# Decode attention: a ring of six key pages, and the copy of the turned probabilities between ScalarE's two exponentials

## The chip, the cores and the metric

The kernel runs on one core of a Trainium2 chip. The metric is device time in microseconds (us) of one execution. Five engines work side by side, each with its own stream of instructions: TensorE (PE; its weight loads are shown as PEld), VectorE (DVE), ScalarE (ACT), GpSimd (POOL) and SyncE (SP), which here does little but issue DMAs. They meet only at semaphores: an instruction may wait until a counter has reached a value, and raises another when it is done.

## What is computed

One inference step of a trunk of two layers for two groups of requests that share the weights: a prompt of 512 tokens, and eight sample sequences of 8 new tokens each, with 1024 past tokens in a paged cache. The first layer is a gated delta net with a convolutional feed-forward; the second is differential attention with its own feed-forward. Only the second layer's attention matters here:

```python
def diff_attention(q, k, v, q_pos, k_pos, lam):      # 8 heads, 2 score maps of width 64 per head
    s = einsum('bqhd,bkhd->bhqk', q, k) * 64 ** -0.5
    s = where(k_pos <= q_pos, s, -inf)
    p = softmax(s).reshape(B, 8, 2, Lq, Lk)
    a = p[:, :, 0] - lam * p[:, :, 1]
    return einsum('bhqk,bkhe->bqhe', a, v)            # then RMS norm, output weights, feed-forward
```

The prompt attends to its own 512 tokens. Each sample sequence attends to its 8 pages of 128 past tokens (`cache_k[page_table]`, `cache_v[page_table]`; a page of keys and a page of values are 512 KB each) and to its own new tokens.

## The kernel before

The attention stage runs from about 1161 us to 1410 us of the span. It goes in eight **pairs**, numbered 0 to 7: pair p does head p of the prompt, and beside it takes in the past keys of sample sequence p and finishes sequence p-1 (softmax, values, selection). A pair has four **quarters** qt = 0 to 3; a quarter is a block of 128 queries of the prompt against (qt+1) x 128 keys. All engines run the same order, written out by hand.

**TensorE**, in a quarter qt of 1 to 3 (`pair`, in the block of TensorE): `prompt_scores(qt)`, which waits until both exponentials of the quarter before are done (`pex`); two half pages of keys turned (`turn_pages`: 4 transposes for each half page, into one of two PSUM banks, of which ScalarE empties that of the even halves and VectorE that of the odd ones); `turn_probs(qt-1)`, the transposes of the mixed probabilities of the quarter before; two more half pages; `values(qt-1)`, which waits until ScalarE has copied those transposes out of PSUM (`pae`); and then a part of the sequence before: `d_values` for its past pages 0 to 3 in quarter 1 and for pages 4 to 7 and the new tokens in quarter 2, `d_select` in quarter 3. After quarter 3 come `d_scores_mm`, the scores of the sequence whose keys were just turned.

**VectorE** (`p_max`, `k_odd`, `p_mix`, `p_out`): in each quarter the maximum of the scores, two odd halves of keys out of PSUM, the mix of the two maps (it waits for both exponentials), and the output of the quarter before.

**ScalarE** (`pair` in its block, L2435 on): in each quarter `k_even` (an even half of keys out of PSUM), `p_exp` (L2390: two exponentials, one for each map m, of 128 x n scores with n = (qt+1) x 128, each followed by a read of its sum), in quarter 1 `head_log`, then `p_turned(qt-1)` (L2399: the 128 x n copy of the transposed probabilities that `values(qt-1)` waits for), then `k_even` again. In quarter 1 a `head_exp` and in both quarters 1 and 2 four `v_page` follow (L2410): ScalarE reads a page's number into a register, waits until the sequence before is through with that value page (`d_pv`), and issues the load on its own DMA queue. In quarter 2 of pair 7, ScalarE also splits a block of the output weights (`weights(woutB, 0)`).

**SyncE** loads the key pages into a ring `Kr` of `KRING` = 4 slots (`page`, L641 to L645: it reads the page's number, waits until the page four before it has been turned (`k_tr`), issues the load). Before the first page it waits for the end of the stage before. It then issues key pages 0 to 7 of sequence 0, its eight value pages, key pages 0 to 3 of sequence 1, and after that a loop over the pairs issues four pages of sequence p and four of sequence p+1. After the loop it issues the first block of the output weights (L674), then the last four key pages, and a second block when all scores are done (L677).

The masks and tables of the constants `C` (L152) fill 2706 floats of each partition. From the second layer's attention on only the identity and the ones in front are read: GpSimd copies the causal mask and the masks of the new tokens to bf16 tiles (L2683 to L2685, counted by `b_masks`), and the rotary tables are copied away too.

Of the kernel before, what the change touches and what calls it, by code (L numbers as in the profile page):

```python
# [19 lines left out]
ACT = mybir.ActivationFunctionType  # L20
AX = mybir.AxisListType

P = 128
D = 1024
KB = D // P
SEQ = 512
NS = 8
# [14 lines left out]
PAST = 1024  # L42
PAGE = 128
NPG = PAST // PAGE
KRING = 4
EPS = 1e-6
LAM_INIT = 0.8 - 0.6 * 0.7408182206817179
SA = CA - 1 + TS
# [13 lines left out]
C_ID, C_ONE, C_PROMPT, C_SAMPLE = 0, 128, 256, 768  # L62
# [15 lines left out]
O_C = O_RB + T  # L78
# [8 lines left out]
def yoco_step(nc, io):  # L87
# [7 lines left out]
    with ctx:  # L95
# [14 lines left out]
        PS = ctx.enter_context(nc.psum_tensor("PS", [P, 8, 512], F32))  # L110
# [4 lines left out]
        def shaped(v, shape):  # L115
            if len(shape) == 2:
                v = v.rearrange("p (a b) -> p a b", a=shape[0])
            if len(shape) == 3:
                v = v.rearrange("p (a b c) -> p a b c", a=shape[0], b=shape[1])
            return v  # L120

        def size(shape):
            n = 1
            for s in shape:
                n *= s
            return n

        def at(off, *shape):
            n = size(shape)
            return shaped(place(off, n, F32), shape)  # L130
# [26 lines left out]
        def small(*shape):  # L157
            v = at(sm[0], *shape)
            n = 1
            for s in shape:  # L160
                n *= s
            sm[0] += n
            assert sm[0] <= O_S
            return v
# [31 lines left out]
        nmx, lsum, rl, cmix = small(4, 2), small(4, 2), small(4, 2), small(4)  # L196
# [34 lines left out]
        o = oz + H * T  # L231
# [27 lines left out]
        o = O_R  # L259
# [16 lines left out]
        def kv_scale(n, j):  # L276
# [3 lines left out]
        o = O_R  # L280
# [2 lines left out]
        QT = at(o, H, T); OT = at(o, H, T); ol = at_r(o, H, T)  # L283
        o += H * T
        oh, oh_f = at_r(o, H, T), as_f(o, H, T)
        Kr = at(o, KRING, D)
        tok = [at(o, 512), at(o + 512, 512)]
        ra, rbb = at(o + 1024, 512), at(o + 1536, 512)
        cosr, sinr = at(o + 2048, NT + 1, 64), at(o + 2368, NT + 1, 64)
# [3 lines left out]
        o = O_NT  # L293
        KT = at(o, H, PAST); o += H * PAST
        Vr = at(o, NPG, D); o += NPG * D
        Pm = [at(o + n * 1024, 2, 512) for n in range(2)]; o += 2048
# [29 lines left out]
        ld_kp = [sem(f"ld_kp{n}") for n in range(NPG)]  # L326
# [29 lines left out]
        b_masks, o_sqP, o_hi, o_loD, o_loP, o_samp = (sem(n) for n in (  # L356
            "b_masks", "o_sqP", "o_hi", "o_loD", "o_loP", "o_samp"))
# [8 lines left out]
        psc, pmx, pex, pam, pat, pae, ppv, poe = (sem(n) for n in (  # L366
            "psc", "pmx", "pex", "pam", "pat", "pae", "ppv", "poe"))
        k_tr, k_evD, k_evA, d_q, d_sc, d_mx, d_ex, d_pt, d_pe, d_pv, d_o, d_ov, d_sel = (sem(n) for n in (
            "k_tr", "k_evD", "k_evA", "d_q", "d_sc", "d_mx", "d_ex", "d_pt", "d_pe", "d_pv", "d_o", "d_ov", "d_sel"))

        K_BANK = (3, 7)
# [104 lines left out]
        def _(sp):  # L476
# [164 lines left out]
            def page(cache, slot, landed, n, free=None, count=None):  # L641
                idx = sp.value_load(pages[0:1, n], min_val=0, max_val=cache_k.shape[0] - 1)  # L642
                if free is not None:
                    sp.wait_ge(free, count)
                sp.dma_start(slot, cache[bass.ds(idx, 1)].rearrange("a p h d -> p (a h d)")).then_inc(landed, 16)  # L645

            def k_page(s, j, dyn):
                page(cache_k, Kr[:, j % KRING], ld_kp[j], bass.ds(NPG * s + j, 1) if dyn else slice(NPG * s + j, NPG * s + j + 1),
                     k_tr if dyn or s or j >= KRING else None, 2 * NPG * s + (2 * (j - KRING) + 2))

            def v_page(s, j):
                page(cache_v, Vr[:, j], ld_vp[j], slice(NPG * s + j, NPG * s + j + 1))

            def pair_pages(p, more, dyn):

                for j in range(KRING, NPG):
                    k_page(p, j, dyn)
                if more:
                    for j in range(KRING):
                        k_page(p + 1, j, dyn)  # L660

            for j in range(KRING):
                k_page(0, j, False)
            for j in range(KRING, NPG):
                k_page(0, j, False)
            for j in range(NPG):
                v_page(0, j)
            for j in range(KRING):
                k_page(1, j, False)
            with sp.Fori(1, NS - 1) as p:  # L670
                pair_pages(p, True, True)
            w_outB = b_w_out[0].rearrange("(k p) n -> p k n", p=P)
            sp.wait_ge(psc, 4 * (H - 2) + 4)
            sp.dma_start(woutB.raw[0], w_outB[:, :, 0:P]).then_inc(ld_wo[0], 16)  # L674
            pair_pages(NS - 1, False, False)
            sp.wait_ge(psc, 4 * H + 4)
            sp.dma_start(woutB.raw[1], w_outB[:, :, P:2 * P]).then_inc(ld_wo[1], 16)  # L677
            sp.wait_ge(d_pv, (NPG + 1) * NS)
# [22 lines left out]
        def _(pe):  # L701
# [3 lines left out]
            def tr(out, in_, n=P):  # L705
                return nc.tensor.transpose(out, in_, ident[0:n, 0:n])  # L706
# [150 lines left out]
            for ks in (range(5), range(5, KB)):  # L857
                for f in range(2):
                    last = in_tile(0, f, ks)
# [3 lines left out]
            for c in range(NQ):  # L863
                last = tr(PS[:, 6 + c // 12, RA * (c % 12):RA * (c % 12 + 1)], rowsI[0:RA, c * P:(c + 1) * P], RA)
# [7 lines left out]
            for k in range(KB):  # L872
                for t in range(NT):
                    mm(PS[32 * t:32 * t + 32, 7, 0:P], wabg[:, k, :], hT[:, k, t * P:(t + 1) * P], k == 0, k == KB - 1)
                last = mm(PS[0:32, 6, 0:ST], wabg[:, k, :], hT[:, k, SEQ:T], k == 0, k == KB - 1)
# [11 lines left out]
            for c, tri, end in ((0, C_PROMPT, ones), (NT * H, C_SAMPLE, C[:, C_SAME:C_SAME + P])):  # L887
                v = gateS if c else gate[:, 0:NT, :].rearrange("p a h -> p (a h)")
                n = 4 if c else NT * H
                mm(PS[:, 7, c:c + n], C[:, tri:tri + P], v)  # L890
                last = mm(PS[:, 7, NU + c:NU + c + n], end, v)
# [9 lines left out]
            for b in range(16):  # L901
                last = tr(PS[0:TA, 4 + b // 4, (b % 4) * P:(b % 4 + 1) * P], tailA[:, b, :])
# [4 lines left out]
            for b in range(16, NQ):  # L907
                last = tr(PS[0:TA, 4 * (b // 4 - 4), (b % 4) * P:(b % 4 + 1) * P], tailA[:, b, :])
# [228 lines left out]
            for m in range(KB):  # L1137
# [4 lines left out]
                for k in range(KB):  # L1142
                    last = mm(PS[:, m % 4, 0:T - SPLIT], woutS[m][:, k, :], zT[:, k, SPLIT:T], k == 0, k == KB - 1)
# [46 lines left out]
            for n in range(6):  # L1190
                for h in range(2):
                    pe.wait_ge(kv_split, 2 * n + h + 1)
                    for t in range(NT + 1):
# [11 lines left out]
                        last = kv_steps(n, h, t)  # L1205
# [13 lines left out]
                        if n in (2, 3) and h and 1 <= t <= 3:  # L1219
                            q = 3 * (n - 2) + t - 1  # L1220
# [43 lines left out]
            def turn_pages(s, first, h0, n):  # L1264

                for h in range(h0, h0 + n):
                    j = h // 2
                    if h % 2 == 0:
                        pe.wait_ge(ld_kp[j], 16 * s + 16)
                    if not (first and h < 2):  # L1270
                        pe.wait_ge(k_evD if h % 2 else k_evA, NPG * s + j)
                    for c in range(4):
                        q = 4 * (h % 2) + c
                        last = tr(PS[:, K_BANK[h % 2], c * P:(c + 1) * P], Kr[:, j % KRING, q * P:(q + 1) * P])
                    last.then_inc(k_tr, 1)

            def d_scores_mm(s, parts):
# [746 lines left out]
        def _(act):  # L2024
# [4 lines left out]
            def f(out, in_, func, **kw):  # L2029
                return A.activation(out, in_, func, **kw)  # L2030
# [32 lines left out]
            with nc.allow_non_contiguous_dma(reason="small rows"):  # L2063
# [6 lines left out]
                n = NS * (CA - 1)  # L2070
# [20 lines left out]
            for n in range(2):  # L2091
                last = copy(abT[0:32, P + n * ST:P + (n + 1) * ST], PS[0:32, 6, 0:ST])
# [41 lines left out]
            for n in range(2):  # L2134
                last = copy(sumT[0:32, P + n * ST:P + (n + 1) * ST], PS[0:32, 6 - n, 0:ST])
# [225 lines left out]
            for n in range(6):  # L2361
# [6 lines left out]
                if n in (2, 3):  # L2368
                    for t in range(NT + 1):
                        rows = P if t < NT else ST  # L2370
                        act.wait_ge(kv_mm, 5 * n + t + 1)
                        c = slice((n - 2) * 512, (n - 1) * 512)
# [5 lines left out]
                else:  # L2378
                    last = NT - 1 if n == 5 else NT - 2
# [7 lines left out]
                    half(2 * n + 3)  # L2387
            turned(19)

            def p_exp(p, qt):  # L2390
                n = (qt + 1) * P
                act.wait_ge(pmx, 4 * p + (qt + 1))
                act.wait_ge(pam, 4 * p + (qt + 3))
                for m in range(2):
                    last = f(Pm[qt % 2][:, m, 0:n], PS[:, m, 0:n], ACT.Exp, bias=nmx[:, qt, m:m + 1],
                             accum_out=lsum[:, qt, m:m + 1])
                last.then_inc(pex, 1)

            def p_turned(p, qt):  # L2399
                n = (qt + 1) * P  # L2400
                act.wait_ge(pat, 4 * p + (qt + 5))
                act.wait_ge(ppv, 4 * p + (qt + 3))
                copy(ATm[qt % 2][:, 0:n], PS[:, 2, 0:n]).then_inc(pae, 1)
# [31 lines left out]
            def pair(p, s):  # L2435
                first = s is None
                if not first:
                    act.wait_ge(d_sc, s + 1)
                k_even(p, 0)
                if not first:  # L2440
                    d_exp(s)
                p_exp(p, 0)
                k_even(p, 1)
                for qt in range(1, NT):
                    if not first and qt == 1:
                        d_pe_copy(s)
                    k_even(p, 2 * qt)
                    p_exp(p, qt)
                    if not first and qt == 1:
                        head_log(p - 1, PS[:, 0:2, SEQ // 2:SEQ], hrb.rearrange("p (m n) -> p m n", m=2))  # L2450
                    p_turned(p, qt - 1)
                    k_even(p, 2 * qt + 1)
                    if not first and qt == 1:
                        head_exp(p - 1)
                    if p == H - 1 and qt == 2:
                        act.wait_ge(ld_wo[0], PER_WO + 16)
                        weights(woutB, 0)
                    if not first and qt < 3:
                        for j in range(4 * qt - 4, 4 * qt):
                            v_page(p, j)  # L2460
                p_turned(p, NT - 1)
# [326 lines left out]
```

## Time and profile before

| what | us |
|---|---|
| time before, median of 3 runs | 1913.44 (1908.77 to 1915.76) |
| the profiled execution, its own time | 1914.84 |
| its span in the trace | 1912.8 |
| attention, pair 0, in the table by stretch | 1162.0 to 1194.1 |
| pairs 1 to 7 | about 30.7 each, to about 1409 |

The trace belongs to the profiled execution, so sums are made against its 1914.84 us: the span of 1912.8 us and 2.04 us around it. The page of the profile gives the busy time of each engine, the chain of work that ended last, the groups of instructions by line, and the DMA issues. The trace behind it can be asked for a timeline (one row for a run of instructions of one line and shape: start, duration, what, and in brackets the idle time before it and what ended it), for the waits (who waited for whom: total, times, longest), for the chain in order of time, and for a table by stretch. Most matrix work has the helper lines L703 (matmul) and L706 (transpose); ScalarE's helpers are L2030 (a function) and L2033 (a copy).

### The profile page before, as it was taken

The numbers are of one execution on the slowest core, as the hardware profiler recorded it, in microseconds if no ns is written. First come the engines' busy times: TensorE is split into PE (matmuls) and PEld (weight loads), VectorE is DVE, ScalarE is ACT, GpSimd is POOL, SyncE is SP. The second block draws the span as 40 slices with busy tenths as digits, with TensorE's granted clock in tenths as the row PEclk, the third lists the DMA queues.
The fourth block names the chain that finished last, engine by engine and source line by source line (L and its number), as shares of the span: only waits on it lengthen the run. The fifth ranks groups of instructions, "written<-read, shape, count | busy, mean of one in ns | idle before, by whom it ended". The sixth has DMA issues, their size and how long they took to land.

```text
span 1912.8 us, 36312 instructions
## 1 busy us (share of the span) xinstructions
PE 1831.5 (96%) x14073; PEld 1688.9 (88%) x14073; DVE 997.2 (52%) x1661; ACT 636.3 (33%) x1115; POOL 819.4 (43%) x708
## 2 busy tenths in 40 slices
PE   7999999999889999999999997898989999999997
PEld 6999999999879999999997885555559999999997
DVE  5898456665555514524457245555552551552452
ACT  4432334444324312222232323444442431222221
POOL 5455434334556545635570000000038654564556
PEclk9999999999999999999999998999999999999999
DMA  5222210003462223223222316778744332322321
GB/s 147 66 78 77 77 30 23 1 1 102 120 189 80 88 77 88 77 77 91 64 88 96 127 57 221 283 265 296 262 131 112 109 88 77 88 78 76 92 62 54
DMA packets 244831, 201.83 MB, mean 106 GB/s; under 512 B 7573, under 2 KB 217751, under 8 KB 244481
## 3 DMA queue, kind: packets, MB, share of 16 engines
q1 hardware_dynamic: 235556, 170.48, 29.5%
q10 hardware_dynamic: 9164, 29.80, 4.3%
q8 instruction: 78, 1.28, 0.3%
q14 instruction: 33, 0.27, 0.0%
HBM read 187.72 MB, written 12.53 MB: 105 GB/s over the span
## 4 chain that ended last, share of the span: by engine, by line
PE 81%; DVE 7%; ACT 3%; issue 2%; ACTq 1%; POOL 1%; DMA 1%; SPq 0%; DVEq 0%; POOLq 0%
PE PS L703 77%; PE PS L706 4%; DVE f L1420 2%; DVE f L1492 1%; ACT f L2030 1%; ACT f L2033 1%; ACTq L2413 1%; DMA f<-in_cache_k 1%; DVE r L1438 1%; ACTq L2411 1%; POOL r L2514 1%; DVE f L1417 0%; DVE r L1756 0%; DVE f L1909 0%; SPq L642 0%
## 5 line engine op out<-in xcount | busy, mean ns | idle before, releaser
L703 PE MATMUL PS<-r,r 128*128 128x288 f32 (+2 forms) x9120 | 1306.9, 305 | 12.7 <-DVE r L1438 5.0
L703 PEld LDWEIGHTS PS<-r,r 128*128 128x128 f32 x9120 | 1256.0, 189 | 47.1 <-DVE r L1438 6.6
L1420 DVE TENSOR_TENSOR f<-PS,f 128x512 f32<-128x512 f32 (+9 forms) x433 | 208.2, 509 | 462.1 <-PE PS L703 449.7
L2649 POOL TENSOR_TENSOR r<-f,r 128x1024 fp32r<-128x1024 f32 x128 | 312.9, 2448 | 299.7 <-ACT r L2033 299.2
L2033 ACT ACTIVATE r<-f 128x1024 fp32r<-128x1024 f32 (+3 forms) x251 | 236.3, 953 | 440.7 <-PE PS L703 349.6
L703 PE MATMUL PS<-f,f 128*32 128x256 f32 (+13 forms) x2252 | 216.4, 361 | 13.9 <-ACT f L2033 10.1
L2033 ACT ACTIVATE f<-PS 128x512 f32<-128x512 f32 (+7 forms) x231 | 121.0, 553 | 277.1 <-PE PS L706 152.1
L2504 POOL TENSOR_TENSOR f<-f 128x1 f32<-128x1 f32 (+4 forms) x133 | 97.1, 730 | 259.3 <-PE PS L703 197.1
L2030 ACT ACTIVATE f<-f 128x64 f32 (+7 forms) x212 | 99.7, 490 | 317.6 <-DVE f L1802 179.3
L706 PE MATMUL PS<-f,f 128*128 128x128 f32 (+7 forms) x1189 | 166.0, 281 | 37.8 <-ACT f L2033 14.0
L2504 POOL TENSOR_TENSOR f<-f,f 128x512 f32<-128x512 f32 (+1 forms) x147 | 131.5, 916 | 150.6 <-ACT f L2033 71.6
L703 PEld LDWEIGHTS PS<-f,f 128*32 128x32 f32 (+4 forms) x2252 | 137.7, 138 | 64.3 <-issue 31.0
L706 PEld LDWEIGHTS PS<-f,f 128*128 128x128 f32 (+7 forms) x1189 | 131.5, 143 | 70.2 <-issue 40.9
L703 PE MATMUL PS<-f 128*128 128x128 f32 x1440 | 172.6, 279 | 9.1 <-DVE f L1420 6.0
L703 PEld LDWEIGHTS PS<-f 128*128 128x128 f32 x1440 | 166.9, 193 | 13.2 <-DVE f L1420 7.2
L1417 DVE COPY f<-PS 128x512 f32<-128x512 f32 (+9 forms) x174 | 102.2, 591 | 141.2 <-PE PS L703 76.4
L2514 POOL TENSOR_TENSOR r<-f,r 128x1024 fp32r<-128x1024 f32 x32 | 80.4, 2519 | 104.4 <-ACT r L2033 103.5
L1420 DVE TENSOR_TENSOR f<-f,PS 128x64 f32<-128x64 f32 (+2 forms) x157 | 59.8, 429 | 112.5 <-POOL f L2504 109.5
L1802 DVE SCALAR_TENSOR_TENSOR f<-f,f,f 128x592 f32<-128x592 f32 x88 | 116.5, 1324 | 3.1
L1492 DVE SCALAR_TENSOR_TENSOR f<-f,f,f 128x600 f32<-128x600 f32 x72 | 106.8, 1483 | 2.6
L2548 POOL TENSOR_TENSOR r<-f,r 128x1024 fp32r<-128x1024 f32 x24 | 60.0, 2500 | 65.5 <-ACT r L2033 65.2
L1420 DVE TENSOR_TENSOR r<-f,r 128x576 f32 (+2 forms) x57 | 58.1, 1021 | 49.4 <-ACT r L2033 49.4
(78 smaller groups left out, 753.8 us busy)
## 6 DMA issues: line engine op xcount, KB each, us to landing
f<-in_f_w_up SPq DMA_DIRECT2D x88, 512.0 KB, 3.8
f<-in_cache_k SPq DMA_DIRECT2D x64, 512.0 KB, 5.4
f<-in_cache_v ACTq DMA_DIRECT2D x56, 512.0 KB, 6.2
f<-in_a_w_in SPq DMA_DIRECT2D x32, 512.0 KB, 4.2
f<-in_f_w_down SPq DMA_DIRECT2D x32, 512.0 KB, 3.6
f<-in_a_w_out SPq DMA_DIRECT2D x16, 512.0 KB, 4.9
f<-in_w_kv SPq DMA_DIRECT2D x8, 1024.0 KB, 5.2
out<-f SPq DMA_DIRECT2D x13, 512.0 KB, 5.3
```

What stands on the lines that cost most here:

```text
L703: return nc.tensor.matmul(out, lhsT, rhs, start=start, stop=stop)
L706: return nc.tensor.transpose(out, in_, ident[0:n, 0:n])
L1417: return V.tensor_copy(out, in_)
L1420: return V.tensor_tensor(out, a, b, op)
L1492: ins = V.scalar_tensor_tensor(cv[:, 0:m], pad[:, a:a + m], tp[:, w + a:w + a + 1], cv[:, 0:m], ALU.mult, ALU.add)
L1802: ins = V.scalar_tensor_tensor(cv[:, 0:m], pad[:, a:a + m], tp[:, w + a:w + a + 1], cv[:, 0:m], ALU.mult, ALU.add)
L2030: return A.activation(out, in_, func, **kw)
L2033: return A.activation(out, in_, ACT.Copy)
L2504: return G_.tensor_tensor(out, a, b, ALU.mult)
L2514: G_.tensor_tensor(w.lo2[n], w.raw2[n], w.hi_f[n], ALU.subtract).then_inc(w_lo, 1)
L2548: G_.tensor_tensor(inW.lo2[n], inW.raw2[n], inW.hi_f[n], ALU.subtract).then_inc(w_lo, 1)
L2649: G_.tensor_tensor(upW.lo2[n], upW.raw2[n], upW.hi_f[n], ALU.subtract).then_inc(w_lo, 1)
```

## The change

The ring has six slots. Slots 0 and 1 lie in the place of the constants' masks from column 256 on, slots 2 to 5 where the four slots were. The page of number n (8 x sequence + page) goes to slot n % 6 and waits until page n-6 has been turned. The loop over the pairs on SyncE is written out, all pages with fixed numbers; SyncE waits once for `b_masks`. The first block of the output weights is issued after page 59 as before, and page 59 is now issued when page 53 has been turned, not page 55.

On ScalarE, `p_exp` is called for one map at a time, and `p_turned(qt-1)` stands between the two calls: it came after both and, in quarter 1, after `head_log`.

```diff
-KRING = 4
+KRING = 6
-        Kr = at(o, KRING, D)
+        Kr = [at(O_C + C_PROMPT + n * D, D) for n in range(2)] + [at(o + n * D, D) for n in range(4)]
...
-            def k_page(s, j, dyn):
-                page(cache_k, Kr[:, j % KRING], ld_kp[j], bass.ds(NPG * s + j, 1) if dyn else slice(NPG * s + j, NPG * s + j + 1),
-                     k_tr if dyn or s or j >= KRING else None, 2 * NPG * s + (2 * (j - KRING) + 2))
+            def k_pages(first, last):
+                for n in range(first, last):
+                    page(cache_k, Kr[n % KRING], ld_kp[n % NPG], slice(n, n + 1), k_tr if n >= KRING else None,
+                         2 * (n - KRING) + 2)
...
-            for j in range(KRING):
-                k_page(0, j, False)
-            for j in range(KRING, NPG):
-                k_page(0, j, False)
+            sp.wait_ge(b_masks, 3)
+            k_pages(0, NPG)
             for j in range(NPG):
                 v_page(0, j)
-            for j in range(KRING):
-                k_page(1, j, False)
-            with sp.Fori(1, NS - 1) as p:
-                pair_pages(p, True, True)
+            k_pages(NPG, NPG * (NS - 1) + 4)
             w_outB = b_w_out[0].rearrange("(k p) n -> p k n", p=P)
             sp.wait_ge(psc, 4 * (H - 2) + 4)
             sp.dma_start(woutB.raw[0], w_outB[:, :, 0:P]).then_inc(ld_wo[0], 16)
-            pair_pages(NS - 1, False, False)
+            k_pages(NPG * (NS - 1) + 4, NPG * NS)
...
-            def p_exp(p, qt):
+            def p_exp(p, qt, m):
                 n = (qt + 1) * P
-                act.wait_ge(pmx, 4 * p + (qt + 1))
-                act.wait_ge(pam, 4 * p + (qt + 3))
-                for m in range(2):
-                    last = f(Pm[qt % 2][:, m, 0:n], PS[:, m, 0:n], ACT.Exp, bias=nmx[:, qt, m:m + 1],
-                             accum_out=lsum[:, qt, m:m + 1])
-                last.then_inc(pex, 1)
+                if m == 0:
+                    act.wait_ge(pmx, 4 * p + (qt + 1))
+                    act.wait_ge(pam, 4 * p + (qt + 3))
+                last = f(Pm[qt % 2][:, m, 0:n], PS[:, m, 0:n], ACT.Exp, bias=nmx[:, qt, m:m + 1],
+                         accum_out=lsum[:, qt, m:m + 1])
+                if m:
+                    last.then_inc(pex, 1)
...
                     k_even(p, 2 * qt)
-                    p_exp(p, qt)
+                    p_exp(p, qt, 0)
+                    p_turned(p, qt - 1)
+                    p_exp(p, qt, 1)
                     if not first and qt == 1:
                         head_log(p - 1, PS[:, 0:2, SEQ // 2:SEQ], hrb.rearrange("p (m n) -> p m n", m=2))
-                    p_turned(p, qt - 1)
                     k_even(p, 2 * qt + 1)
```

## Rows read from the trace of the kernel before

**Rows 1.** The page: the chain that ended last, share by engine.

```profile
PE 81%; DVE 7%; ACT 3%; issue 2%; ACTq 1%; POOL 1%; DMA 1%; SPq 0%; DVEq 0%; POOLq 0%
```

**Rows 2.** Busy by stretch: us; PE, PEld, DVE, ACT, POOL; granted clock, DMA share, GB/s.

```profile
1162.00:1194.10 32.10, 25.86 (x181) 16.96 (x178) 15.92 (x35) 11.69 (x31) 2.55 (x10) 0.82 0.87 322
...
1286.20:1316.80 30.60, 27.14 (x256) 17.12 (x256) 17.36 (x40) 12.86 (x35) 1.95 (x6) 1.00 0.75 276
```

**Rows 3.** PE's waits, 1161 to 1403 us: waiter <- releaser: total us, times, longest.

```profile
PE PS L706 <- ACT f L2033: 14.0, 25, 1.7
PE PS L703 <- ACT f L2033: 10.1, 23, 0.6
PE PS L706 <- DMA f<-in_cache_k: 4.3, 3, 3.0
```

**Rows 4.** Timeline of PE in pair 4: start, us, line, shapes, [idle before <- releaser].

```profile
1292.92 3.20 PE L703 MATMUL PS<-f,f 128*128 128x128 f32 x38 [0.46 <-ACT f L2033]
...
1298.83 1.06 PE L706 MATMUL PS<-f,f 128*128 128x128 f32 x8 [1.39 <-ACT f L2033]
1300.14 4.20 PE L703 MATMUL PS<-f,f 128*128 128x128 f32 x48 [0.25 <-ACT f L2033]
...
1307.73 3.16 PE L703 MATMUL PS<-f,f 128*128 128x128 f32 x26 [0.61 <-ACT f L2033]
```

**Rows 5.** Timeline of ACT in pair 4: second exponentials, head_log, copies behind them.

```profile
1291.56 0.48 ACT L2030 ACTIVATE f<-PS,f 128x256 f32<-128x256 f32 x1
...
1292.01 0.69 ACT L2030 ACTIVATE f<-PS,f 128x512 f32<-128x512 f32 x1
1292.58 0.78 ACT L2033 ACTIVATE f<-PS 128x128 f32<-128x128 f32 x2
...
1299.14 0.58 ACT L2030 ACTIVATE f<-PS,f 128x384 f32<-128x384 f32 x1
...
1299.69 0.88 ACT L2033 ACTIVATE f<-PS 128x256 f32<-128x256 f32 x2
...
1306.53 0.68 ACT L2030 ACTIVATE f<-PS,f 128x512 f32<-128x512 f32 x1
...
1307.19 0.97 ACT L2033 ACTIVATE f<-PS 128x384 f32<-128x384 f32 x2
```

**Rows 6.** Timeline of PE in pair 0 and at the start of pair 1.

```profile
1179.08 1.77 PE L703 MATMUL PS<-f,f 128*128 128x128 f32 x8 [0.29 <-ACT f L2033]
...
1184.24 2.79 PE L703 MATMUL PS<-f,f 128*128 128x128 f32 x22 [0.61 <-ACT f L2033]
...
1192.61 1.09 PE L706 MATMUL PS<-f,f 128*128 128x128 f32 x8 [0.92 <-DMA f<-in_cache_k]
```

**Rows 7.** Timeline of SP's queue in pair 0: eight key pages, eight value pages.

```profile
1162.01 13.02 SPq L645 DMA_DIRECT2D f<-in_cache_k  x8
1175.79 8.03 SPq L645 DMA_DIRECT2D f<-in_cache_v  x8
```

**Rows 8.** Chain in order of time: the load of page 8, issue to landing.

```profile
1184.95 7.62 DMA f<-in_cache_k
```

**Rows 9.** Pair 4: chain and lines of ACT's queue, SP's queue (ns min/median/max).

```profile
L2411 ACTq TENSOR_LOAD <-pages x1: 286/286/286, 1292.7 to 1292.7; - x1
...
1294.05 0.04 ACTq L2413
...
1297.32 0.32 issue
...
L645 SPq DMA_DIRECT2D f<-in_cache_k x1: 338/338/338, 1297.4 to 1297.4; - x1
...
L2413 ACTq DMA_DIRECT2D f<-in_cache_v x56: 344/344/1065, 1202.1 to 1395.8; - x56
```

**Rows 10.** Chain in pair 7, quarter 2: VectorE.

```profile
1393.22 2.57 DVE f L1955
```

**Rows 11.** Timeline of POOL: the three mask copies.

```profile
1001.28 1.09 POOL L2501 CAST b<-f 128x128 bf16<-128x128 f32 x3 [8.14 <-ACT f L2030]
```

More of the change, by code:

```diff
@@ L645, in page @@
                 sp.dma_start(slot, cache[bass.ds(idx, 1)].rearrange("a p h d -> p (a h d)")).then_inc(landed, 16)
-            def k_page(s, j, dyn):
-                page(cache_k, Kr[:, j % KRING], ld_kp[j], bass.ds(NPG * s + j, 1) if dyn else slice(NPG * s + j, NPG * s + j + 1),
-                     k_tr if dyn or s or j >= KRING else None, 2 * NPG * s + (2 * (j - KRING) + 2))
+            def k_pages(first, last):
+                for n in range(first, last):
+                    page(cache_k, Kr[n % KRING], ld_kp[n % NPG], slice(n, n + 1), k_tr if n >= KRING else None,
+                         2 * (n - KRING) + 2)
             def v_page(s, j):
                 page(cache_v, Vr[:, j], ld_vp[j], slice(NPG * s + j, NPG * s + j + 1))
-            def pair_pages(p, more, dyn):
-                for j in range(KRING, NPG):
-                    k_page(p, j, dyn)
-                if more:
-                    for j in range(KRING):
-                        k_page(p + 1, j, dyn)
-            for j in range(KRING):
-                k_page(0, j, False)
-            for j in range(KRING, NPG):
-                k_page(0, j, False)
+            sp.wait_ge(b_masks, 3)
+            k_pages(0, NPG)
             for j in range(NPG):
                 v_page(0, j)
-            for j in range(KRING):
-                k_page(1, j, False)
-            with sp.Fori(1, NS - 1) as p:
-                pair_pages(p, True, True)
+            k_pages(NPG, NPG * (NS - 1) + 4)
             w_outB = b_w_out[0].rearrange("(k p) n -> p k n", p=P)
@@ L1273, in turn_pages @@
                         q = 4 * (h % 2) + c
-                        last = tr(PS[:, K_BANK[h % 2], c * P:(c + 1) * P], Kr[:, j % KRING, q * P:(q + 1) * P])
+                        last = tr(PS[:, K_BANK[h % 2], c * P:(c + 1) * P], Kr[(NPG * s + j) % KRING][:, q * P:(q + 1) * P])
                     last.then_inc(k_tr, 1)
@@ L2441, in pair @@
                     d_exp(s)
-                p_exp(p, 0)
+                p_exp(p, 0, 0)
+                p_exp(p, 0, 1)
                 k_even(p, 1)
```

## The prediction

> **What bounds the kernel now.** The page's chain comes first: TensorE makes up 81% of the chain that ended last [rows 1], so what counts is time in which TensorE stands still. The change touches the attention stage alone, so the next view is the table by stretch. A steady pair has 27.14 us of TensorE in 30.60, and the DMA engines are busy for 0.75 of it; pair 0 has 25.86 in 32.10, with DMA at 0.87 and a mean granted clock of 0.82, so a part of it ran at the lower of the two levels (1.2 and 2.4 GHz) [rows 2]. Then the waits of TensorE over the whole stage give the ceiling for both halves of the change [rows 3]: matmuls that waited for a copy of ScalarE, 10.1 us in 23 waits; waits for a key page, 4.3 us in 3; and transposes that waited for ScalarE's `k_even`, 14.0 us in 25, which the change does not name. All else in the kernel, about 1665 us before and after the stage, is untouched.
>
> The timeline says what the 23 waits are. In pair 4, TensorE stands idle 0.46, 0.25 and 0.61 us ahead of `values` of quarters 1, 2 and 3 [rows 4]: 1.32 us a pair, 9.2 for pairs 1 to 7. Pair 0 adds 0.29 and 0.61 [rows 6]; its first quarter has none. That is 3 x 7 + 2 = 23 waits and 9.2 + 0.9 = 10.1 us, so all of them are `values` waiting for `p_turned`.
>
> **The copy between the exponentials.** No instruction is added or removed; the copy takes the start of the second exponential. In quarter 1 that moves it from 1292.58 to about 1291.56, in quarter 2 from 1299.69 to 1299.14, in quarter 3 from 1307.19 to 1306.53 [rows 5]. How much TensorE gains depends on what ends last then, which is TensorE's own transposes.
> - Quarter 1: they end at 1292.92 - 0.46 = 1292.46. The copy would be done by about 1291.9. The whole 0.46 us goes.
> - Quarter 2: they end at 1300.14 - 0.25 = 1299.89; the copy, 0.4 us or less, by about 1299.5. The 0.25 us goes.
> - Quarter 3: they end at 1307.73 - 0.61 = 1307.12. The copy starts at 1306.53; it and the `k_even` behind it end at 1307.19 + 0.97, and the copy alone takes about half, so it is done at 1307.0 to 1307.05. The 0.61 us goes, with under 0.1 us to spare.
>
> Does the gain reach the end of the pair? Quarter 1 is the doubtful place. Behind `values(0)` TensorE soon stops again, for 1.39 us at 1298.83 [rows 4], because `k_even` on ScalarE stands behind four value-page issues. Those start when `d_values` has freed the first value page: the queue goes on at 1294.05 [rows 9], 1.13 us after `values(0)` began. If `values(0)` starts 0.46 us earlier, so do they, provided ScalarE's sequencer is ready. Its page-number load began at 1292.7, with the end of `head_log` (1292.01 + 0.69), and takes 0.29 plus some 0.2 of register work [rows 9]. `head_log` now stands behind the copy and comes about 0.2 us later, so the sequencer is ready near 1293.4, and the page is free at 1294.03 - 0.46 = 1293.57. I take the full 0.46; the bounds are 0.1 (the queue is ready later than I think) and 0.46. In quarter 2 the value-page issues also follow `values(1)`, and in quarter 3 TensorE's next work is its own. Both gains pass. In pair 7 the 0.25 us of quarter 2 does not: the chain there runs through `head_out` on VectorE, 2.57 us long [rows 10], so I subtract it.
>
> What comes later: the second exponential, by the copy's 0.2 to 0.4 us, and with it `pex`. `p_mix` on VectorE and the next `prompt_scores` wait for that. `p_mix` stands behind `k_odd`, whose half page is turned just before `values` starts; in quarter 3 that copy ends near 1307.85, the second exponential near 1307.6. The next scores come microseconds later. `k_even(2 qt + 1)` keeps its time, since ScalarE does the same work without a gap. Cost: 0, and 0.1 us a quarter if that cover is gone (2 us in all).
>
> Sum of this part: 9.2 + 0.9 - 0.25 = 9.9 us, bounds 6 (quarter 1 gives 0.1 in each pair, and `pex` costs some) and 10.1.
>
> **The ring.** In pairs 1 to 7 TensorE never waits for a key page; the three waits are 3.0 us for page 0, 0.38 for page 1, and 0.92 for page 8 at the start of pair 1 [rows 3, 6]. Page 0 is issued at the same time as before: SyncE waits for the stage before, and the added wait for the masks was met at about 1002.4 us [rows 11]; with it queue the pages, and nobody waits. So 3.0 and 0.38 stay. Page 8 is another matter: it was issued at 1184.95 and took 7.62 us [rows 8], behind eight value pages that had been issued from 1175.79 on [rows 7]. With six slots, pages 4 and 5 wait for nothing and 6 and 7 only for pages 0 and 1, so the eight pages should be out by about 1170 to 1171, not 1175, and the value pages and page 8 follow some 4 us earlier. It was 0.92 late, so this wait goes. Bounds: 0 and 1.3 (with the 0.38). I take 0.9.
>
> In the steady pairs, SyncE issues one page for each page turned, with four slots or with six, so the times of its issues and the bytes in a pair stay the same. One collision is seen: at 1297.32 ScalarE's issue stood still for 0.32 us while SyncE's issue of a key page, 0.338 us long, was running [rows 9]. Both the page turn that releases the one and the values that release the other move by about the same, so I keep it; 0.3 us for each of pairs 1 to 6 either way, or 2 us, is a bound. The written-out loop costs SyncE nothing that anybody waits for. The first output-weight block goes out some 6 us earlier, in pair 6: no waiter, one more possible collision.
>
> The Trainium skill (DMA: Bandwidth & Descriptors, Issuing engines are not separate DMA queues) says that DMAs from all issuers run on the same 16 engines and interleave, and that a second issuer saves only its time of issuing. By that the deeper ring buys no bandwidth, and the sum by it is the same; the 0.32 us in rows 9 says a little more, that the issuing itself is not always saved.
>
> **Sum.** 9.9 + 0.9 = 10.8 us. I take off 0.4 for quarter 3's thin margin and a slow page-number load here and there, which gives 10.4. The profiled execution then goes from 1914.84 to 1904.4; it stood 1.4 us above the median of the runs shown, so the median goes from 1913.4 to **1903.0**, 0.54% less.
>
> **The rivals.**
> 1. *Quarter 1's gain is eaten by the value-page issues.* `k_even` of the next quarter ends no earlier and the 1.39 us stall grows by 0.46. For it: ScalarE is busy without a gap from 1291 to 1298. Against it: the 1294.05 row, where the queue waits for TensorE. 7 x 0.46 = 3.2 us is lost, with small losses in quarter 3 some 4 to 5: about 1907.5.
> 2. *The change does not do what it says at TensorE:* the copy's start is set by something else (its own wait for the transposes), so `values` waits as long as before, and only the ring counts. Against it: in pair 4 the transposes are done 0.4 us or more before the second exponential's start. 0.9 us less: 1912.5.
> 3. *Slower: SyncE, free of its waits, issues back to back on top of ScalarE's value-page issues.* Such an issue takes 0.344 us as a rule and 1.065 in the worst row [rows 9]. The place is the four issues of quarter 1, on TensorE's path in pairs 1 to 7. All four at the worst price cost 4 x 0.72 x 7 = 20 us, minus 10 gained: 1923. It turns into a loss from two such issues a pair on (2 x 0.72 x 7 = 10). Against it: SyncE's issues are released one by one by page turns.
>
> **How the numbers follow.** The forecast, 8 to 12.5 us saved (1900.9 to 1905.4), has 0.62; rival 1, 0.20; rival 2, 0.08; rival 3, 0.06; a larger gain (fewer collisions as well), 0.04. The range reaches over the forecast and rival 1 with the collision bound: 1900 to 1910. A measurement of this kernel can tell about 0.5%, 9.6 us, from no change; that line lies at 1903.9, inside the forecast. Some 0.46 of the forecast's chance lies below it, and with the larger gain faster has 0.50; the same has 0.16 + 0.20 + 0.08 = 0.44; slower 0.06.
>
> **What would show it.** Right: TensorE's 23 waits on ScalarE's copy down from 10.1 us to 1 or less, a pair of 29.3 to 29.5 us, no wait for page 8, page 0's wait unchanged at 3.0, the first value-page issue still about 1.1 us behind the start of `values(0)`. Wrong: the waits of transposes for `k_even` grow from 14.0 us by as much as the other sum shrinks (rival 1); `values` still waits (rival 2); the median issue on ScalarE's queue well above 0.344 us (rival 3); or the granted clock falls in a stretch where it is 1.00 now.

## The result: faster by 0.7%, more than forecast

The changed kernel takes **1898.0 us** (median of 5 runs, 1896.3 to 1902.5) against 1912.1 us for the kernel before in the runs beside it. The ratio is 0.9931, with a 95% interval of 0.9914 to 0.9947: 0.5 to 0.9% less, 13 us in the middle. The forecast was 1903.0 us, 10.4 us less, with a range that ended at 1900. The direction was right and the gain was sized too small.

The profiled execution has a span of 1894.3 us. Against the 1912.8 of before, the difference is 18.5 us, but not all of it is the change. TensorE's first scores of the attention stage begin at 1156.73 us and not at 1160.27: 3.5 us come from work ahead of the stage, which is the same in both kernels (in a second trace of each, below, the stage begins at 1157.84 in the kernel before and at 1154.97 in the changed one). Behind the stage nothing differs. The last sequence's exponential starts 504.8 us before the end of the span in the one and 504.9 us in the other. So some 15 us lie inside the stage in these two traces. That is what has to be explained; the forecast had 10.8 us for it.

The waits of TensorE over the attention stage, to be read against [rows 3] (line numbers have moved: L691 are the matmuls, L694 the transposes, L2021 ScalarE's copies):

```profile
PE PS L694 <- ACT f L2021: 14.9, 26, 1.6
PE PS L694 <- DMA f<-in_cache_k: 3.1, 2, 2.9
...
PE PS L691 <- ACT f L2021: 0.3, 1, 0.3
```

The matmuls' waits for ScalarE's copy are gone: 10.1 us in 23 waits before, 0.3 us in one now, and that one is `d_scores_mm` of pair 0, which waits for `k_even` and not for `p_turned`. The waits of transposes for `k_even` stayed, 14.0 before and 14.9 now. The wait for page 8 is gone, those for pages 0 and 1 stayed.

The table by stretch, pair 0 and pair 3 (us; PE, PEld, DVE, ACT, POOL; granted clock, DMA share, GB/s; the columns are those of [rows 2]):

```profile
1158.40:1187.70 29.30, 24.23 (x181) 15.72 (x177) 15.39 (x35) 11.71 (x31) 2.61 (x10) 0.86 0.97 367
...
1245.40:1273.90 28.50, 26.58 (x256) 17.09 (x256) 17.34 (x40) 12.87 (x35) 1.95 (x6) 1.00 0.79 296
```

A steady pair takes 28.57 us where it took 30.35 (28.84 and 30.68 in pair 4): 1.8 us less, though only 1.32 us of idle time stood ahead of `values`. TensorE's busy time also fell, from 27.14 to 26.58 us, with the same instructions. That 0.56 us is the first hint of what the forecast missed.

TensorE in pair 3 (timeline: start, us, line, shapes, idle before), to be read against [rows 4]:

```profile
1250.58 1.10 PE L694 MATMUL PS<-f,f 128*128 128x128 f32 x8 [0.23 <-ACT f L2021]
1251.51 3.10 PE L691 MATMUL PS<-f,f 128*128 128x128 f32 x38
...
1257.12 1.06 PE L694 MATMUL PS<-f,f 128*128 128x128 f32 x8 [1.19 <-ACT f L2021]
1258.02 4.10 PE L691 MATMUL PS<-f,f 128*128 128x128 f32 x48
...
1262.17 2.73 PE L694 MATMUL PS<-f,f 128*128 128x128 f32 x19
1264.84 3.16 PE L691 MATMUL PS<-f,f 128*128 128x128 f32 x26
```

The transposes of quarter 1 end at 1250.58 + 1.10 = 1251.68 by the profile, and `values(0)` starts at 1251.51, 0.17 us *before* that end. The profile models the end of a matmul, so here a burst that finds its data ready starts under the end of the burst ahead of it. The burst itself is also shorter, 3.10 us where it was 3.20, and in quarter 2 4.10 where it was 4.20. The difference lies in its first matmul, here of `values(0)` in pair 4 of before and in pair 3 now (timeline, one matmul each):

```profile
1292.92 0.38 PE L703 MATMUL PS<-f,f 128*128 128x128 f32 x1 [0.46 <-ACT f L2033]
```

```profile
1251.51 0.28 PE L691 MATMUL PS<-f,f 128*128 128x128 f32 x1
```

So a stop seems to cost more than the idle time that stands in front of it. The experiments test that.

ScalarE in the same pair (timeline), to be read against [rows 5]:

```profile
1250.78 0.28 ACT L2021 ACTIVATE f<-PS 128x128 f32<-128x128 f32 x1
...
1257.42 0.38 ACT L2021 ACTIVATE f<-PS 128x256 f32<-128x256 f32 x1
...
1264.31 0.48 ACT L2021 ACTIVATE f<-PS 128x384 f32<-128x384 f32 x1
1264.68 0.69 ACT L2018 ACTIVATE f<-PS,f 128x512 f32<-128x512 f32 x1
```

The copies end at 1251.06, 1257.80 and 1264.79. The first two are early; the third ends only 0.05 us before `values(2)` starts.

SyncE's queue in pair 0 (timeline), to be read against [rows 7, 8]:

```profile
1158.48 8.14 SPq L645 DMA_DIRECT2D f<-in_cache_k  x8
1167.38 8.05 SPq L645 DMA_DIRECT2D f<-in_cache_v  x8
1176.54 24.90 SPq L645 DMA_DIRECT2D f<-in_cache_k  x12
```

Eight key pages are out 8.1 us after the first (13.0 before), and page 8 is issued 18.1 us after it (22.9 before).

### The profile page after: what moved, and what is told of

Read it like the earlier page. It is cut to its first block, busy times and chain, and to the rows that moved or that the text cites. A ratio compares the mean times of both kernels' runs of the same rounds, so it can differ in the third digit from the quotient of the medians.

```text
span 1894.3 us, 36208 instructions
## 1 busy us (share of the span) xinstructions
PE 1825.1 (96%) x14073; PEld 1686.5 (89%) x14073; DVE 997.7 (53%) x1661; ACT 636.4 (34%) x1115; POOL 819.0 (43%) x708
## 3 DMA queue, kind: packets, MB, share of 16 engines
q8 instruction: 78, 1.28, 0.3%
## 4 chain that ended last, share of the span: by engine, by line
PE 82%; DVE 7%; ACT 3%; ACTq 2%; issue 2%; POOL 1%; DMA 0%; DVEq 0%; SPq 0%; POOLq 0%
PE PS L691 77%; PE PS L694 5%; DVE f L1408 2%; DVE f L1480 2%; ACT f L2021 1%; ACTq L2402 1%; ACTq L2400 1%; DVE f L1405 1%; ACT f L2018 1%; DVE r L1426 1%; POOL r L2505 1%; DVE r L1744 0%; ACT r L2021 0%; DVE f L1626 0%; ACT r L2323 0%
## 5 line engine op out<-in xcount | busy, mean ns | idle before, releaser
L691 PE MATMUL PS<-r,r 128*128 128x288 f32 (+2 forms) x9120 | 1306.2, 304 | 13.1 <-DVE r L1426 4.0
L691 PEld LDWEIGHTS PS<-r,r 128*128 128x128 f32 x9120 | 1255.2, 189 | 47.5 <-issue 5.7
L2021 ACT ACTIVATE r<-f 128x1024 fp32r<-128x1024 f32 (+3 forms) x251 | 236.3, 953 | 440.1 <-PE PS L691 347.8
L691 PE MATMUL PS<-f,f 128*32 128x256 f32 (+13 forms) x2252 | 213.7, 359 | 4.1 <-POOL f L2495 1.6
L2021 ACT ACTIVATE f<-PS 128x512 f32<-128x512 f32 (+7 forms) x231 | 123.8, 552 | 259.8 <-PE PS L694 136.9
L694 PE MATMUL PS<-f,f 128*128 128x128 f32 (+7 forms) x1189 | 166.9, 282 | 37.5 <-ACT f L2021 14.9
L694 PEld LDWEIGHTS PS<-f,f 128*128 128x128 f32 (+7 forms) x1189 | 131.7, 143 | 70.4 <-issue 36.1
L691 PEld LDWEIGHTS PS<-f,f 128*32 128x32 f32 (+4 forms) x2252 | 137.0, 138 | 50.2 <-issue 31.4
L691 PE MATMUL PS<-f 128*128 128x128 f32 x1440 | 171.7, 278 | 6.8 <-DVE f L1408 3.9
L691 PEld LDWEIGHTS PS<-f 128*128 128x128 f32 x1440 | 166.2, 193 | 10.8 <-DVE f L1408 5.1
```

Of the source, the lines that this page charges most:

```text
L691: return nc.tensor.matmul(out, lhsT, rhs, start=start, stop=stop)
L2021: return A.activation(out, in_, ACT.Copy)
```

## The experiments

Theory A: a stop of TensorE costs its idle time, plus about 0.16 us because the burst behind it no longer starts under the end of the burst ahead, plus about 0.1 us in its first matmul. Theory B: a stop costs its idle time, and the rest of the gain came from the ring.

### Each half alone

`order_only` is the kernel before with ScalarE's new order; `ring_only` is the changed kernel with ScalarE's order of before:

```diff
                     p_exp(p, qt, 0)
-                    p_turned(p, qt - 1)
                     p_exp(p, qt, 1)
                     if not first and qt == 1:
                         head_log(p - 1, PS[:, 0:2, SEQ // 2:SEQ], hrb.rearrange("p (m n) -> p m n", m=2))
+                    p_turned(p, qt - 1)
```

> The kernel before with the change of ScalarE's order alone; ring of four key pages and SyncE's loop as before. Theory A (a stop of TensorE costs more than the idle time shown for it: some 0.16 us because the burst behind it can no longer start under the end of the burst ahead of it, and some 0.1 us in its first matmul): pairs 1 to 6 take 28.6 to 28.9 us each, as in the changed kernel, about 11 us less together; total 12 to 13 us less, ratio 0.993 to 0.994. Theory B (the stops are worth their idle time, 1.3 us a pair, and the rest came from the ring, through fewer collisions of the DMA issues): pairs of 29.3 to 29.4 us, total 9 to 10 us less, ratio 0.995.

> The changed kernel with ScalarE's order as before: ring of six, pages issued from a written-out list. Theory A: only pair 0 and the wait for page 8 change, 1 to 2.5 us less, ratio 0.9985 to 0.9995; pairs 1 to 6 stay at 30.3 to 31.0 us. Theory B: pairs 1 to 6 lose some 0.5 us each, 4 to 6 us less in all, ratio 0.997 to 0.998.

Order alone: 1899.1 us, ratio 0.9945 (0.9927 to 0.9964). The ratio lies between what the two theories gave, and its interval holds both, so the pairs have to decide: the steady ones take 28.56 us (28.84 in pair 4, as in the changed kernel), the same as with both halves. Ring alone: 1909.6 us, ratio 0.9991 (0.9981 to 1.0001), which leaves out theory B's 0.997 to 0.998. Its pairs 3 to 6 take 30.34 to 30.50 us, with one of 30.93 (pair 2 had a value-page issue of 1.29 us and ran in part at the lower clock, see the end), so there is no gain in the steady pairs. Theory B falls: the ring does not carry the 0.5 us a pair.

What the ring gives, it gives in pair 1, and in these traces more on the new order than on the old. Pair 1, from the last `d_scores_mm` burst of pair 0 to its own, takes 31.80 us before and 30.57 with the ring alone; with the order alone it takes 31.34, with both 29.07. That is 1.2 us on the old order and 2.3 on the new. Pair 1 of `order_only` shows why (timeline of TensorE):

```profile
1188.11 1.09 PE L706 MATMUL PS<-f,f 128*128 128x128 f32 x8 [1.25 <-DMA f<-in_cache_k]
...
1202.54 1.06 PE L706 MATMUL PS<-f,f 128*128 128x128 f32 x8 [2.39 <-ACT f L2033]
```

TensorE comes sooner, so page 8 is later for it: 1.25 us of waiting and not 0.92. Then the stop for `k_even` in quarter 2 is 2.39 us, where the changed kernel has 1.57 in the same place. ScalarE's four value-page issues ahead of it took 4.46 us there, against 3.66: one of them took 1.23 us, where the same one took 0.38 in the changed kernel. Of the 1.0 us that the ring gave more on the new order, this one issue is some 0.8 and page 8 some 0.3. No run shows that the ring keeps such an issue away.

### One quarter back

The edit of `q2_back`; that of `q3_back` has 3 for 2:

```diff
                     p_exp(p, qt, 0)
-                    p_turned(p, qt - 1)
+                    if qt != 2:
+                        p_turned(p, qt - 1)
                     p_exp(p, qt, 1)
...
+                    if qt == 2:
+                        p_turned(p, qt - 1)
```

> The changed kernel, but in quarter 2 of each pair the copy stands behind both exponentials again. The wait of 0.25 us ahead of values(1) comes back. Theory A: a steady pair grows by 0.25 plus 0.2 to 0.3, to about 29.1 us. Theory B: it grows by 0.25 us, to 28.85.

> The changed kernel, but in quarter 3 of each pair the copy stands behind both exponentials again. The wait of 0.6 us ahead of the values of quarter 2 comes back in both theories. Theory A: a steady pair grows by 0.6 plus 0.2 to 0.3, from 28.6 to about 29.4 us, and the start of values(2) moves by as much against the transposes ahead of it. Theory B: it grows by 0.6 us, to 29.2.

`q2_back`, timeline of TensorE in pair 2:

```profile
1230.02 1.07 PE L694 MATMUL PS<-f,f 128*128 128x128 f32 x8 [1.19 <-ACT f L2021]
1231.32 4.20 PE L691 MATMUL PS<-f,f 128*128 128x128 f32 x48 [0.24 <-ACT f L2021]
```

The idle time is 0.24 us. From the start of the transposes to that of the values it is 1.30 us, where the changed kernel has 0.90: 0.40 and not 0.24. The burst is 4.20 and not 4.10. Steady pairs grow from 28.57 to 29.07 us: 0.50 us, twice the idle time, as theory A says. (Pairs 1 and 4 of this trace ran in part at the lower clock and are left out.)

`q3_back`, timeline of TensorE in pair 3:

```profile
1264.42 3.15 PE L691 MATMUL PS<-f,f 128*128 128x128 f32 x26 [0.61 <-ACT f L2021]
```

Its steady pairs, most of them at 29.23 to 29.25 us, show 0.61 us of idle time ahead of `values(2)` and take 0.67 more. That is nearer to theory B, and theory A's 0.2 to 0.3 on top was wrong here. The rows of the changed kernel say why: the copy ends 0.05 us before `values(2)` starts, so the overlap was hardly won in quarter 3. That can be tested.

### The copy first in quarter 3

```diff
+                    if qt == 3:
+                        p_turned(p, qt - 1)
                     p_exp(p, qt, 0)
-                    p_turned(p, qt - 1)
+                    if qt < 3:
+                        p_turned(p, qt - 1)
                     p_exp(p, qt, 1)
```

> The changed kernel, but in quarter 3 the copy stands ahead of both exponentials. In the changed kernel TensorE shows no idle time ahead of values(2), yet the copy ends only as the transposes do. Theory A (a burst that finds its data ready starts some 0.16 us under the modelled end of the burst ahead of it): values(2) starts 0.1 to 0.2 us earlier against the transposes and a steady pair falls from 28.57 to 28.35 to 28.47 us. Rival (only shown idle time can be won): 28.57 us stays. Either way the second exponential ends when it did.

Timeline of TensorE, quarter 3 of a steady pair:

```profile
1266.48 2.74 PE L694 MATMUL PS<-f,f 128*128 128x128 f32 x19
1269.06 3.17 PE L691 MATMUL PS<-f,f 128*128 128x128 f32 x26
```

`values(2)` now starts 2.58 us after the start of its transposes and not 2.67, and 0.16 us under their modelled end. Steady pairs fall to 28.47 to 28.51 us. So 0.08 us were won where no idle time was shown at all, a little under the lower end of what was expected: the overlap came, the 0.1 us in the burst did not. The time, 1900.4 us in a single run, is of no use for so small a step; the pairs of the trace are.

### What is left in the stage

Three things still stop TensorE: pages 0 and 1, the value-page issues on ScalarE ahead of `k_even`, and `k_even` itself. Two edits take away the first two. `early_pages` issues pages 0 and 1 while the projections still run, and `values_on_sync` moves the value pages of pairs 1 to 7 to SyncE, between the key pages that come free at the same time. `all_three` is both, with the copy first in quarter 3.

```diff
                 if n % 2 and 3 <= n < 11:
                     out_kv((n - 3) // 2)
+                if n == 3:
+                    sp.wait_ge(ld_pt, 16 * 5)
+                    sp.wait_ge(b_masks, 3)
+                    k_pages(0, 2)
...
+            for s in range(1, NS):
+                n = NPG * s
+                k_pages(min(n + 8, NPG * NS), min(n + 10, NPG * NS))
+                for j in range(4):
+                    v_page(s, j)
+                k_pages(min(n + 10, NPG * NS), min(n + 12, NPG * NS))
...
+                for j in range(4, NPG):
+                    v_page(s, j)
+                k_pages(min(n + 12, NPG * NS), min(n + 16, NPG * NS))
...
-                    if not first and qt < 3:
-                        for j in range(4 * qt - 4, 4 * qt):
-                            v_page(p, j)
```

The first part is `early_pages`, in SyncE's loop over the projections' weights; the other two are `values_on_sync`, on SyncE and on ScalarE.

> The changed kernel, but key pages 0 and 1 are issued some 100 us earlier, while the key and value projections still run: their two slots lie in the place of the masks, free since about 1002 us. If the wait for page 0 (2.9 us) and the lower clock that holds through pair 0 are two halves of one cost: both waits for pages 0 and 1 go, TensorE's half-speed stretch gets shorter, pair 0 loses 4 to 6 us and the total is 0.2 to 0.35% below the changed kernel (ratio to before 0.990 to 0.991). Rival: the clock falls for the 2.95 us of idle time ahead of the stage anyway and the pages behind are late instead: under 2 us.

> The changed kernel, but the value pages of pairs 1 to 7 are issued by SyncE, between the key pages, so that ScalarE's queue is free ahead of k_even in quarters 2 and 3. If the stop of 1.2 to 1.5 us ahead of the third half page of quarter 2 is what is left on ScalarE: it falls to 0.2 to 0.4 us, steady pairs go from 28.6 to 27.3 to 27.6 us, 7 to 9 us in all, ratio to before 0.989. Rival: SyncE's sixteen issues a pair of about 1.1 us hold up key pages, waits for cache_k appear and less than 3 us is won.

> The three edits together (the copy first in quarter 3, pages 0 and 1 early, value pages on SyncE). If their gains add: 12 to 15 us below the changed kernel, ratio to before 0.985 to 0.987. If they fall on the same waits: no better than the best of them alone, about 0.989.

`values_on_sync`: 1891.6 us, ratio to before 0.9898 (0.9877 to 0.9920). Its pairs 1 to 6 take 27.53 or 27.54 us, all of them, and the waits for `k_even` fall (TensorE's waits over the stage):

```profile
PE PS L704 <- ACT f L2031: 4.7, 15, 0.4
PE PS L704 <- DMA f<-in_cache_k: 3.4, 2, 3.1
```

They were 14.9 us in 26 waits. No wait for a key page is added (these two are for pages 0 and 1), so SyncE can carry sixteen issues a pair. The spread of the pairs, 28.57 to 28.84 in the changed kernel, is gone as well. Slow issues are not gone: one value page took 1.28 us to issue on SyncE's queue in pair 6 of this trace. Pair 6 still took 27.53 us: on SyncE's queue nobody waits for it.

`early_pages`: pair 0, from its first scores to its last `d_scores_mm` burst, takes 24.1 us and not 27.6. That is the 3.1 us of idle time ahead of pages 0 and 1 and a little more, under the 4 to 6 us expected, though the mean granted clock of pair 0 rose as expected, from 0.82 in the changed kernel to 0.87. The total, 1897.5 us with a ratio of 0.9926 (0.9903 to 0.9948), missed the 0.990 to 0.991 expected and can't be told from the changed kernel's. In its trace the granted clock is below 1 in pair 1 too (table by stretch, pairs 0 and 1):

```profile
1157.80:1181.90 24.10, 22.03 (x147) 14.10 (x147) 13.80 (x33) 11.92 (x30) 1.05 (x5) 0.87 0.89 339
1181.90:1212.90 31.00, 28.05 (x261) 18.30 (x261) 17.43 (x39) 12.81 (x34) 1.94 (x6) 0.94 0.93 348
```

Pair 1 takes 31.0 us where the changed kernel's takes 29.1. Whether that fall of the clock belongs to the edit or to this one execution is open, and with it why the runs did not get faster.

`all_three`: **1883.8 us**, ratio 0.9853 (0.9832 to 0.9874), the fastest version of this study, 14 us below the changed kernel. Its pairs 1 to 6 take 27.45 us, pair 0 takes 23.8, and no pair behind it shows a lower clock. The gains add: of the 12.7 us that the stage loses against the changed kernel, 8.3 stand in pairs 1 to 7 of `values_on_sync`, 3.7 in pair 0, and 0.7 are left for quarter 3.

### The price of one stop, measured by itself

On `all_three`, no value-page issue on ScalarE follows quarter 1, so a stop there can run through to the end of the pair.

```diff
-                    if qt < 3:
+                    if qt == 2:
                         p_turned(p, qt - 1)
                     p_exp(p, qt, 1)
...
+                    if qt == 1:
+                        p_turned(p, qt - 1)
```

> The kernel with the three edits together, but in quarter 1 the copy stands behind both exponentials and head_log again. Here no value-page issue on ScalarE follows, so what the stop costs can run through to the end of the pair. The wait of 0.46 us ahead of values(0) comes back. Theory A (idle time plus some 0.16 of overlap lost plus 0.1 in the first matmul): a pair grows from 27.45 to 28.1 to 28.2 us. Theory B (idle time alone): to 27.9 us.

Timeline of TensorE, quarter 1 of a steady pair:

```profile
1248.68 1.09 PE L707 MATMUL PS<-f,f 128*128 128x128 f32 x8 [0.23 <-ACT f L2034]
1250.24 3.20 PE L704 MATMUL PS<-f,f 128*128 128x128 f32 x38 [0.47 <-ACT f L2034]
```

0.47 us of idle time. From the start of these transposes to that of the values it is 1.56 us, where `all_three` has 0.94, and the burst is 3.20 and not 3.10; that makes 0.72. The pairs grow from 27.45 to 28.19 us, 0.74 us, in each of six pairs. Theory A had said 0.65 to 0.75, theory B 0.45. So here the stop costs 0.27 us more than is shown for it.

### Both kernels once more

> The kernel before, profiled once more. If the half-speed stretch of 13.65 us in pair 0 of its trace (10.24 in the changed kernel's and in most others) belongs to it: 13.65 us again, and pair 0 of 29.3 us from its first scores to the last scores of the sequence. If it is chance: 10.24 us and a pair 0 of about 28.1 us, as with the ring alone. Steady pairs 30.3 to 30.4 us in both.

> The changed kernel, profiled once more: steady pairs 28.57 us, 28.84 where one key-page issue of SyncE meets a value-page issue; a half-speed stretch of 10.24 us in pair 0 if that belongs to the kernel, 6.8 or 13.7 if it is chance. A further stretch of 3.41 us at half speed in a later pair, as in two of the variants, would cost about 1.9 us.

Pair 0 in the table by stretch, from the first scores to the last `d_scores_mm` burst: the kernel before in the trace that the prediction had, `before_again`, and the changed kernel.

```profile
1160.30:1189.50 29.20, 23.79 (x147) 15.40 (x147) 13.95 (x33) 11.94 (x30) 1.05 (x5) 0.77 0.80 291
```

```profile
1157.80:1186.10 28.30, 23.02 (x148) 14.39 (x148) 14.02 (x33) 11.83 (x30) 1.05 (x5) 0.82 0.82 299
```

```profile
1156.70:1184.30 27.60, 22.39 (x147) 14.26 (x147) 13.81 (x33) 11.94 (x30) 1.05 (x5) 0.82 0.90 341
```

With the same granted clock, pair 0 of the kernel before takes 28.3 us, so 1.0 of the 1.7 us that the two first traces differ by in pair 0 was the clock of one execution. The steady pairs of `before_again` take 30.44 to 31.16 us, not the 30.3 to 30.4 expected: there, too, some of ScalarE's issues took longer (the longest 1.045 us, against 0.397 and, in `after_again`, 0.677 in the changed kernel). `after_again` has steady pairs of 28.55 to 28.57, two of 28.84 and 28.85, and 27.7 us in pair 0.

## Why the forecast was too small

- **What the change takes away: right.** The 23 waits of `values`, 10.1 us, are all gone; the wait for page 8 went; those for pages 0 and 1 stayed at 2.94 and 0.20 us. The eight key pages were out in 8.1 us, as worked out, and page 8 was issued 4.9 us sooner after the first (4 were estimated).
- **Does quarter 1's gain reach the end of the pair? Right.** The first value-page issue moved with `values(0)`: it follows 1.32 us after in pair 3, and followed 1.26 us after in pair 4 of before. Rival 1 needed the `k_even` waits to grow by 3.2 us; they grew by 0.9. The later second exponential cost nothing that shows: in both kernels TensorE waits for an exponential once in the stage, 0.5 us at the start of pair 0.
- **Quarter 3's thin margin: right**, and it counts for more than the forecast knew. The copy is just in time to remove the idle time, but not in time for the overlap (0.67 us where 0.61 was shown).
- **The failed step: the price of a stop.** The sum took the idle time ahead of the 23 waits, 1.32 us a pair, for all they cost. Undone one by one they cost 0.67 us (quarter 3, shown 0.61) and 0.50 us (quarter 2, shown 0.24), and 0.74 us in quarter 1 (shown 0.47) when nothing behind eats it. A clean steady pair, one without a slow issue, lost 1.78 us and takes 28.57, not the 29.3 to 29.5 of the forecast. This is 0.46 us a pair more than the term of the sum, 2.8 us over pairs 1 to 6. By place, the 15.0 us between the two first traces are 9.6 in pairs 2 to 6 (6.6 in the sum), 2.7 in pair 1 (2.2), 1.7 in pair 0 (0.9) and 1.0 in pair 7 (1.1).
- **Collisions: a wrong reading.** The forecast took the 0.32 us at 1297.32 for a collision of ScalarE's issue with one of SyncE. The same stop stands at the same issue, the last of quarter 1 in pair 4, in all ten traces that have these pages on ScalarE's queue; in one of them SyncE's issue had ended before the stop began (rows at the end). That is why pair 4 takes 28.84 us and not 28.57. What else stands above clean pairs comes from single slow value-page issues. Those over 0.5 us number eight in the three traces with ScalarE's order of before, and seven in the seven with the new order or most of it; SyncE was issuing beside only one of the 15. Pairs 2 to 6 stood 1.0 us in all above five clean pairs in the first trace of before and 2.2 us in the second; in the two of the changed kernel it is 0.3 and 0.5. The mildest reading is 0.5 us of gain, the best 1.9; the forecast left up to 2 us open either way. What makes an issue slow, and why fewer are with the new order, was not tried.
- **The ring: its size was right.** 0.9 was forecast. Pair 1 lost 2.73 us in all, which is the 1.78 of a steady pair and 0.95. The ring alone gave 1.2 there: the 0.92 us of page 8 and 0.3, about what a stop costs beyond its idle time. The 2.3 on the new order hold one slow issue of `order_only`, and are not a further term.
- **The clock.** 1.0 us between the two first traces is a longer stretch at the lower level in pair 0 of the one execution of before. The kernel before has the shorter stretch as well, in `before_again`, so the change need not have caused it, and the forecast had no term for it. Without it pair 0 lost 0.7 us, less than the 0.9 of the sum.
- **Rivals 2 and 3 are out.** `values` does not wait any more, and the median value-page issue stayed at 0.344 us; the longest took 0.397 and 0.677 us in the two traces of the changed kernel, 1.065 and 1.045 in those of before.
- The range's lower end, 1900, came from adding up idle times, and the time fell out below it. With the 0.46 us a pair more, the forecast would have been about 1900 and the range's lower end about 1897.

## What to carry to other kernels

The idle time that the profile showed ahead of a burst of matmuls was less than the stop cost, in all three places where it was tried: 0.24, 0.47 and 0.61 us on the row, 0.50, 0.74 and 0.67 us in the pair. So it pays to look at short stops that recur often. When a change makes one engine faster, price the transfers it waits for on the new timing, not on the old: page 8 was 0.92 us late on the old order and 1.25 on the new. When a stop is put down to a neighbour, look whether it also stands where the neighbour is not there. And a DMA issue that stands on a compute engine's queue ahead of an operation that TensorE waits for is on TensorE's path: moving 56 of them to SyncE gave 1.0 to 1.5 us a pair.

## What the hardware showed that was not expected

- A burst whose data was ready started 0.16 to 0.17 us under the modelled end of the burst ahead of it, and where its data was there early it was 0.1 us shorter than one that had to wait (3.10 against 3.20 us, 4.10 against 4.20); the 0.1 us lie in its first matmul.
- ScalarE's queue stood still for 0.32 us ahead of one and the same value-page issue in ten traces, so an issue of SyncE beside it is not needed for that. In `before_again` (chain in order of time; timeline of SyncE's queue):

```profile
1293.83 0.32 issue
```

```profile
1293.43 0.34 SPq L645 DMA_DIRECT2D f<-in_cache_k  x1
```

SyncE's issue had ended at 1293.77, and the next began after the stop. The Trainium skill (DMA: Bandwidth & Descriptors, Issuing engines are not separate DMA queues) says that initiating DMAs on several engines saves only the time on the sequencer. The 0.32 us, which the prediction set against it, does not speak against it. What the stop is, no run shows.
- The granted clock can fall in the middle of the stage. Pairs of three variants ran in part at 1.2 GHz: pair 2 of `ring_only`, pairs 1 and 4 of `q2_back`, pair 1 of `early_pages`. Each of these four falls began within 2 us behind a stop of TensorE for `k_even` of 1.45 to 1.99 us. But stops as long, up to 2.39 us in `order_only`, had no fall behind them, so what sets one off is open. In the three traces with the value pages on SyncE's queue, where no such stop is left, pairs 1 to 6 had none. Pairs 3 and 4 of `q2_back` (table by stretch):

```profile
1244.00:1273.00 29.00, 26.79 (x260) 17.10 (x260) 17.43 (x39) 12.93 (x34) 1.94 (x6) 1.00 0.80 288
1273.00:1303.90 30.90, 28.49 (x257) 17.84 (x256) 17.43 (x39) 12.92 (x34) 1.94 (x6) 0.94 0.78 281
```

Pair 4 took 30.96 us beside 29.06 in pair 3, 1.9 more, of which 0.3 stands in every pair 4: 1.6 us for this fall. The other three give 1.1 to 1.5, as estimated by taking off the longer stop for `k_even` and, in `q2_back`, the 0.50 us of its own stop. A trace with one of them must not be read pair by pair against a trace without.
